# Decoder trunk on eight cores: the last block of each norm summed by TensorE alone, the next mixer's weight loads issued in a row, one transpose later, and a finer final norm

**Trace summary.** How to read it: one execution, slowest core, us unless ns; L and a number is a source line. 1 busy time by engine, 2 the same in 40 slices (tenths; PEclk the granted TensorE clock), 3 DMA queues, 4 the chain that set the end, 5 groups by cost and what they waited for, 6 DMA issues and landing times.

```text
span 2815.6 us, 50590 instructions; the slowest of 8 cores (2803.9 to 2815.6 us)
## 1 busy us (share of the span) xinstructions
PE 2705.1 (96%) x18416; PEld 1562.9 (56%) x18416; DVE 1447.7 (51%) x2442; ACT 975.9 (35%) x2084; POOL 472.0 (17%) x588
## 2 busy tenths in 40 slices
PE   5999999999999999999989899999999999999997
PEld 2557754555555555546545585546555555554563
DVE  5764435556454344563657553363664443545546
ACT  4312313563222022247533032147522211223473
POOL 0000003233000000141510001051510000003324
PEclk9999999999999999999999999999999999999998
DMA  8254340674334212338632517208644331214378
GB/s 211 34 101 69 64 81 16 103 130 95 69 65 76 41 31 46 52 56 143 128 70 42 112 33 121 38 16 143 108 94 83 53 63 32 47 33 78 59 132 201
DMA packets 78174, 223.20 MB, mean 79 GB/s; under 512 B 10384, under 2 KB 24336, under 8 KB 77744
## 3 DMA queue, kind: packets, MB, share of 16 engines
q0 software_dynamic: 50688, 181.43, 38.8%
q1 hardware_dynamic: 27248, 38.55, 4.7%
HBM read 383.82 MB, written 19.62 MB: 143 GB/s over the span
## 4 chain that ended last, share of the span: by engine, by line
PE 87%; DVE 5%; DMA 3%; ACT 2%; issue 2%; POOL 1%; SPq 0%; DVEq 0%; POOLq 0%; ACTq 0%
PE PSA L332 74%; PE PSA L496 4%; DVE H L1038 2%; PE PSA L592 2%; DMA TT<-cv 1%; PE PSA L353 1%; DMA XP<-xt 1%; PE PSA L603 1%; DMA WB<-wst 1%; PE PSA L616 1%; PE PSA L643 1%; DVE XP L1045 1%; PE PSA L427 1%; PE PSA L436 1%; ACT H L770 1%
## 5 line engine op out<-in xcount | busy, mean ns | idle before, releaser
L332 PE MATMUL PSA<-H,WB 128*128 128x416 bf16 (+2 forms) x8704 | 1598.1, 345 | 29.4 <-DMA WB<-wst 13.1
L332 PEld LDWEIGHTS PSA<-H,WB 128*128 128x128 bf16 x8704 | 851.8, 98 | 732.3 <-issue 49.4
L332 PE MATMUL PSA<-YA,WB 128*128 128x512 bf16 (+2 forms) x3328 | 683.2, 363 | 4.5 <-DVE YA L1153 3.8
L332 PEld LDWEIGHTS PSA<-YA,WB 128*128 128x128 bf16 x3328 | 321.2, 98 | 328.8 <-issue 7.9
L1359 POOL DMA_DIRECT2D WB<-wst x224 | 120.3, 541 | 1881.2 <-PE PSA L332 1531.4
L770 ACT ACTIVATE H<-XP 128x512 bf16<-128x512 f32 (+1 forms) x296 | 179.1, 619 | 314.8 <-DVE XP L1045 309.3
L1249 DVE TENSOR_TENSOR TT<-PSA,TT 128x416 f32<-128x416 f32 (+1 forms) x160 | 94.1, 588 | 314.9 <-PE PSA L332 314.1
L1045 DVE TENSOR_TENSOR XP<-PSA,XP 128x512 f32<-128x512 f32 x256 | 173.6, 686 | 160.0 <-PE PSA L332 159.7
L1038 DVE SCALAR_TENSOR_TENSOR H<-XP,GV,RS 128x512 bf16<-128x512 f32 x256 | 205.7, 855 | 79.4 <-ACT RS L765 79.4
L1390 POOL TENSOR_TENSOR SCX<-SCX,H 128x512 f32<-128x512 f32 x128 | 188.3, 1471 | 127.5 <-ACT H L770 126.0
L1297 DVE TENSOR_REDUCE MX<-PSA 128x2 f32<-128x512 f32 x128 | 82.5, 686 | 189.4 <-PE PSA L592 189.3
(11 more groups left out here) (131 smaller groups left out, 1943.6 us busy)
## 6 DMA issues: line engine op xcount, KB each, us to landing
WB<-wst POOLq DMA_DIRECT2D x216, 512.0 KB, 6.4
TT<-ckt POOLq DMA_DIRECT2D x64, 512.0 KB, 10.7
TT<-cv POOLq DMA_DIRECT2D x64, 512.0 KB, 16.8
XP<-xt SPq DMA_DIRECT2D x8, 1024.0 KB, 23.7
yt<-XP SPq DMA_DIRECT2D x4, 2048.0 KB, 9.0
TT<-memt SPq DMA_DIRECT2D x16, 128.0 KB, 4.0
nmk<-TT SPq DMA_DIRECT2D x16, 128.0 KB, 8.8
nmv<-TT SPq DMA_DIRECT2D x16, 128.0 KB, 11.4
```

The lines of the kernel that those rows point to most:

```text
L332: ins = pe.matmul(PSA[:, b, 0:m], lhsT=wv[:, kc, col0:col0 + 128], rhs=src[:, kc, t0:t0 + m], start=(kc == rows[0]), stop=(kc == rows[-1]))
```

**Starting point.**

| what | before |
|---|---|
| times of three runs, us | 2822.13, 3081.63, 3324.74 (median 3081.63) |
| the profiled execution's own time, us | 2817.18 |
| its span on the slowest core (all eight: 2803.9 to 2815.6), us | 2815.6 |
| TensorE matmul busy, us | 2705.1 (96%) |
| VectorE / ScalarE / GpSimd busy, us | 1447.7 / 975.9 / 472.0 |
| chain that ended last, by engine | TensorE 87%, VectorE 5%, DMA 3%, ScalarE 2%, issue 2%, GpSimd 1% |
| a store of 2 MB of the output, from issue to landing, us | 9.0 |

**Task.**

```python
for i in range(DEPTH):                       # DEPTH = 4, D_MODEL = 1024, SEQ = 2048
    hp = rms_norm(xp, norm_mix_g[i])
    if i % 2 == 0:
        op, buf_p, _ = pool_sgu_mixer(hp, zero_buf, 0, *prm)
    else:
        op, buf_p = short_conv_mixer(hp, zero_buf, w_in_c[j], conv_w[j], w_out_c[j])
    xp = xp + op
    kp, vp = memory_kv(mem_prompt, norm_mem_g[i], w_k[i], w_v[i])
    xp = xp + cross_attend(rms_norm(xp, norm_xattn_g[i]), kp, vp, w_q[i], w_o[i])
    # the samples (xs) go through the same layers beside it
y_prompt = rms_norm(xp, norm_final_g)        # x * rsqrt(mean(x * x) + EPS) * g
```

**Patch.** For block 3 of every norm GpSimd's additions go, and TensorE multiplies all eight squares by ones, each as it is ready. GpSimd issues the two loads of `w_q` that surrounded the addition, and the six first loads of the next mixer, without an addition between. The transposes of unit 15 (`turn(15)`) stand behind group 4 of block 2 instead of group 2. In the last norm, block 3 has its own row of reciprocal roots (`RS8`), block 2 is scaled one group at a time beside block 3's additions (four of eight) and the rest after them, and block 3 is stored in four pieces of 512 KB.

```diff
@@ -184,6 +184,8 @@
         STK = [tally("store_kv%d" % s, 16) for s in range(4)]
         STY = [tally("store_y%d" % s, 16) for s in range(2)]
 
+        STL = [tally("store_last%d" % s, 16) for s in range(4)]
+
         XP = sb("XP", [128, 8, NT], F32)
         H = sb("H", [128, 8, NT], BF16)
         YA = sb("YA", [128, 8, NT], BF16)
@@ -235,6 +237,7 @@
         SQA = SCXf[:, 0:512]
         SS, E64, P64 = SCXf[:, 0:128], SCXf[0:64, 128:384], SCXf[0:64, 384:512].bitcast(BF16)
         JK = TT[:, 0, :].bitcast(BF16)[:, 2080:3104].rearrange("p (a b) -> p a b", a=2)
+        RS8 = KT[:].rearrange("p a b -> p (a b)").bitcast(F32)[:, 0:512]
         EE = TB[:, 0, 0:2048].rearrange("p (u k m) -> p u k m", u=2, k=4)
         KV = [TT[:, k // 2, :].bitcast(BF16)[:, (k % 2) * 2048:(k % 2) * 2048 + 2048] for k in range(NKV)]
 
@@ -342,13 +345,14 @@
                 else:
                     own(b, AC, "ln", nn, bi)
                 GRP["ss", nn, bi] = b
-                if nn:
+                each = nn == 0 or bi == 3
+                if not each:
                     pe.wait_ge(*AC.at("sq", nn, bi))
-                added = nn and bi < 4
+                added = not each and bi < 4
                 if added:
                     pe.wait_ge(*PO.at("added", nn, bi))
                 for kc in (0, 1, 6, 7) if added else range(8):
-                    if nn == 0:
+                    if each:
                         pe.wait_ge(*AC.at("sq", nn, bi, kc))
                     ins = pe.matmul(PSA[:, b, 0:m], lhsT=onesb[:], rhs=H[:, kc, t0:t0 + m],
                                     start=(kc == 0), stop=(kc == 7))
@@ -723,7 +727,7 @@
                     out_group((i, 2), nxt, 2, fc, wo[fc // 2], None)
                     for s in values_of(16 + fc):
                         sample_mixed(s)
-                    if fc == 2:
+                    if fc == 4:
                         turn(15)
                 bs = acc(DV, "xs", i, 2)
                 GRP["xs", i, 2] = bs
@@ -755,9 +759,9 @@
 
         def scalar_engine(act):
             def rstd(nn, bi):
-                rs, n = (RSS[:], NS) if bi == 4 else (RS[:], 512)
+                rs, n = (RSS[:], NS) if bi == 4 else (RS8 if (nn, bi) == (8, 3) else RS[:], 512)
                 act.wait_ge(*MM.at("ss", nn, bi))
-                if 0 < bi < 4:
+                if 0 < bi < 4 and (nn, bi) != (8, 3):
                     act.wait_ge(*DV.at("h", nn, bi - 1, 7))
                 act.activation(out=rs, in_=PSA[:, GRP["ss", nn, bi], 0:n], func=AF.Ln, bias=EPSC[:, 0:1],
                                scale=1.0 / D).then_inc(*AC.inc("ln", nn, bi))
@@ -1030,7 +1034,7 @@
 
             def normed(nn, bi, kc0, kc1):
                 t0, n = BLK[bi]
-                rs = RSS[:] if bi == 4 else RS[:]
+                rs = RSS[:] if bi == 4 else RS8 if (nn, bi) == (8, 3) else RS[:]
                 if kc0 == 0:
                     dve.wait_ge(*AC.at("rs", nn, bi))
                 for kc in range(kc0, kc1):
@@ -1044,7 +1048,10 @@
                 dve.wait_ge(*MM.at("x", *name, fc, bi))
                 dve.tensor_tensor(out=XP[:, fc, t0:t0 + n], in0=PSA[:, b, 0:n], in1=XP[:, fc, t0:t0 + n],
                                   op=ALU.add).then_inc(*DV.inc("x", *name, fc, bi))
-                if 2 <= fc <= 5 and bi:
+                if (nn, bi) == (8, 3):
+                    if 3 <= fc <= 6:
+                        normed(nn, 2, fc - 3, fc - 2)
+                elif 2 <= fc <= 5 and bi:
                     normed(nn, bi - 1, 2 * fc - 4, 2 * fc - 2)
 
             def out_last(name, nn):
@@ -1052,6 +1059,8 @@
                 dve.tensor_tensor(out=XP[:, :, 2048:2064],
                                   in0=PSA[:, GRP["xs", *name], 0:128].rearrange("p (c s) -> p c s", c=8),
                                   in1=XP[:, :, 2048:2064], op=ALU.add).then_inc(*DV.inc("xs", *name))
+                if nn == 8:
+                    normed(nn, 2, 4, 8)
                 normed(nn, 3, 0, 8)
                 normed(nn, 4, 0, 8)
 
@@ -1407,10 +1416,8 @@
                                base=0, channel_multiplier=1).then_inc(*PO.inc("identb"))
             pool.wait_ge(*XL[0].at(0))
             weights(1)
-            pool.wait_ge(*XH[2].at(0))
-            weights(1)
-            pool.wait_ge(*XL[4].at(0))
-            weights(3)
+            pool.wait_ge(*XH[3].at(0))
+            weights(4)
             pool.wait_ge(*TL.at(0))
             for j in range(2):
                 ins = pool.affine_select(out=WT[:, j], in_=WST[:, j], pattern=[[0, 4], [1, 128]], compare_op=ALU.is_ge,
@@ -1427,9 +1434,7 @@
                     cache(i, 0, 6)
                 for bi in range(3):
                     add(nn, bi)
-                weights(1)
-                add(nn, 3)
-                weights(1)
+                weights(2)
                 cache(i, 6, 16)
                 weights(2)
                 cache(i, 16, 22)
@@ -1446,10 +1451,7 @@
                 add(nxt, 2)
                 weights(2)
                 if i + 1 < DEPTH:
-                    weights(1)
-                add(nxt, 3)
-                if i + 1 < DEPTH:
-                    weights(5)
+                    weights(6)
 
 
         def sync_engine(sp):
@@ -1504,7 +1506,7 @@
                     sp.dma_start(out=nsv_d[j], in_=NSV).then_inc(*STO.inc("nsv", j))
                     memory_store(i, 12, 16)
                 else:
-                    sp.wait_ge(*PO.at("added", 2 * i, 3))
+                    sp.wait_ge(*PO.at("added", 2 * i, 2))
                     sp.dma_start(out=SCX[:], in_=sconvt_d[j]).then_inc(*PL.inc(i))
                     sp.wait_ge(*MM.at("t", i - 1, 15))
                     memory_load(i)
@@ -1517,10 +1519,18 @@
                     sp.dma_start(out=cxs_d[j], in_=CXS[:]).then_inc(*STO.inc("cxs", j))
             for bi in range(5):
                 t0, n = BLK[bi]
+                if bi == 3:
+                    for k in range(4):
+                        sp.wait_ge(*DV.at("h", 8, 3, 2 * k + 1))
+                        sp.dma_start(out=yt_d[:, 2 * k:2 * k + 2, t0:t0 + n],
+                                     in_=XP[:, 2 * k:2 * k + 2, t0:t0 + n]).then_inc(*STL[k].inc(0))
+                    continue
                 sp.wait_ge(*DV.at("h", 8, bi, 7))
                 sp.dma_start(out=yt_d[:, :, t0:t0 + n], in_=XP[:, :, t0:t0 + n]).then_inc(*STY[bi % 2].inc(bi))
             sp.wait_ge(*STY[0].at(4))
-            sp.wait_ge(*STY[1].at(3))
+            sp.wait_ge(*STY[1].at(1))
+            for k in range(4):
+                sp.wait_ge(*STL[k].at(0))
             sp.wait_ge(*STO.at("cxs", 1))
             sp.wait_ge(*CP.at(3))
             for k in range(4):
```

**Effect.** About level: a run takes 0.17% less time than it did.

| | before | after |
|---|---|---|
| median of 21 runs, us | 2821.86 | 2817.73 |
| profiled execution, its own time, us | 2817.18 | 2820.8 |
| its span on the slowest core (all eight), us | 2815.6 (2803.9 to 2815.6) | 2819.2 (2797.3 to 2819.2) |
| VectorE / GpSimd busy, us | 1447.7 / 472.0 | 1434.6 / 396.2 |

The ratio is 0.9983, with a 95% interval of 0.9976 to 0.9991: 2 to 7 us less. Ratios and means are taken only where the cores kept their clock, since some executions of either kernel are some per cent longer as a whole. In a second measurement, on another chip, the same kernel came to 0.9988 (0.9977 to 0.9998). The profiled execution of after is by chance 3.6 us above that of before, so the two traces say where time went, not how much in all.

What follows compares the result with a forecast made beforehand. The prediction took TensorE, busy 96% of the span, to bound the kernel. Its terms, 6.0 - 1.4 - 4 - 3 = -2.4 us, gave 2815 us beside the profiled execution's 2817.2; the range was 2798 to 3085 us.

Steps and rivals of the forecast that it cites:

- Added matmuls, +6.0 us: TensorE's sums of block 3: seven norms get four more matmuls behind no other wait, 0.86 us each norm, +6.0 us.
- 1.4 us of GpSimd's wait: At the seams where TensorE waited for GpSimd: 4.0 us in all, 2.6 of them at the end, so -1.4 us.
- Early weight loads, -4 us at attention 1 into mixer 2: TensorE waited 6.8 us there for weights; the second load, issued earlier, still queues behind its neighbours: -4 us.
- The end, -3 us: Last eight scalings about 3 us earlier by filling VectorE's 5.33 us gap; four stores gain little more: -3 us in all.
- The moved transposes, 0: Moving the transposes of unit 15 removes no wait that the prediction saw: 0.

**Why the prediction was right in its direction and half the size.**

The forecast was 2.4 us less, 2815 us; measured were 2817.7 us at a ratio of 0.9983 (0.9976 to 0.9991), some 5 us less than before, and 0.9988 in a second measurement. One core of each pair of neighbours trails the other, and the slowest of these trailing cores sets the time. The main cause of the outcome is in two halves. As a mean over the trailing cores the end changed alone gave 1.7 us, all but the end gave 2.2 us, and the whole, on another chip, 3.9 us (each to some 0.5 us). In the traces the second half is what remains of gains at the starts of attentions 1 and 3 (1.5 us each) and at attention 1 into mixer 2 (2.6 to 4.1 us), after losses at the two other entries into a mixer (3.1 to 4.9 us each). Of these losses 3.4 us come from loads that the change sets free too early. That the forecast came as near as it did is partly luck: a cost that didn't arise, a gain that was given back and a loss that nobody foresaw cancel in part.

- **Added matmuls, +6.0 us, less 1.4 us of GpSimd's wait: mis-sized.** TensorE's busy time did rise by 5.9 us (2705.1 to 2711.0). But with the sums of norms 1 to 7 changed alone, the trailing cores lost only 0.2 us in the mean, and the loss of the early loads is in that figure. (The kernel's ratio there, 1.0009 with an interval to 1.0018, would by itself leave room for the 4.6 us.) The forecast counted GpSimd's share of the waits and left out VectorE's. At the start of attentions 1 and 3 TensorE had waited 1.84 us each for VectorE's additions, 3.7 us in all, and no longer does, although the sum there has eight matmuls instead of four (before, then after):

```profile
1251.97 3.61 PE L332 MATMUL PSA<-H,WB 128*128 128x512 bf16 x16 [1.84 <-DVE XP L1045]
1255.42 1.03 PE L353 MATMUL PSA<-H,onesb 128*128 128x512 bf16 x4
```

```profile
1257.28 3.61 PE L335 MATMUL PSA<-H,WB 128*128 128x512 bf16 x16
1260.73 1.89 PE L357 MATMUL PSA<-H,onesb 128*128 128x512 bf16 x8
```

  In the trace with the sums alone changed, attentions 1 and 3 start 1.5 us earlier for it and attentions 0 and 2 as before: 3.0 us less at these four, where the forecast's two terms give 2.0 us more (4 x 0.86 - 1.4). Added matmuls at these seams were paid out of the wait that stood there, not on top of it.
- **Why VectorE is freer.** Without GpSimd's additions beside them the scalings took 802 ns each instead of 855. In the trace of before, two scalings of which only the last 0.4 us ran beside an addition of GpSimd took 1.40 us, and the next pairs, with more of one beside them, 1.71 us:

```profile
2786.70 1.40 DVE L1038 SCALAR_TENSOR_TENSOR XP<-XP,GV,RS 128x512 f32<-128x512 f32 x2
...
2787.72 1.41 POOL L1390 TENSOR_TENSOR SCX<-SCX,H 128x512 f32<-128x512 f32 x1 [1.43 <-ACT H L770]
...
2788.63 1.71 DVE L1038 SCALAR_TENSOR_TENSOR XP<-XP,GV,RS 128x512 f32<-128x512 f32 x2
...
2789.64 1.71 POOL L1390 TENSOR_TENSOR SCX<-SCX,H 128x512 f32<-128x512 f32 x1 [0.52 <-ACT H L770]
```

  The Trainium skill, page "SBUF — State Buffer", section "Who interferes with whom", says that a VectorE instruction with two SBUF inputs contends with a GpSimd instruction that reads SBUF. By that the trace agrees in kind: the pair was 0.31 us longer.
- **Early weight loads, -4 us at attention 1 into mixer 2: right at that seam, but given back at others.** A leading core waited 1.43 us there instead of 6.97. Trailing cores waited 4.0 us instead of 6.3 in the mean (core 7 went from 2.19 + 4.62 to 1.52 + 3.26 us). With these loads held back in the changed kernel that wait came back (6.2 us), but the waits for weights at the entries into mixers 1 and 3 fell to 1.7 and 0.9 us, from 2.1 to 3.1 us each with the whole change, and the trailing cores ended as with the whole change (3.8 against 3.9 us below before, on two chips). On the cores that set the time the early loads gave nothing in sum that the runs can tell.
- **A term that was missing: the loads behind the addition.** The diff moves a wait of SyncE's queue from the last addition to the one before. That let the convolution's state and the memory tokens go 16.9 us earlier, 650.5 instead of 667.4 us, beside the weights of the last projection, whose three loads then landed after 8.3 to 13.5 us instead of 5.4 to 10.2. At attention 0 into mixer 1 the trailing cores waited 3.1 us for weights in the mean (core 7: 1.29 + 2.04 us) instead of 1.5. With only these loads held until the last square, the kernel took 0.9973 of before (0.9962 to 0.9984) against 0.9988 for the whole change on the same chip, 3.4 us less on the trailing cores. Some 2 to 3 us of loss at each of the two entries remain even then, and their cause stays open.
- **The end, -3 us: the mechanism was right, the size was 1.7.** The forecast was that the last scalings start 3 us earlier and that storing block 3 in four pieces gains little more, because block 2's store runs into them. After block 3's last addition the last scalings began 1.8 us earlier on the slowest core (4.5 instead of 6.2 us): VectorE's wait fell from 5.33 to 0.31 us, but 2.73 us of that gap went to block 2's rest. The four pieces gained nothing: from the start of the last scalings to the end it took 14.1 us before and after, since block 2's store now lies just ahead of them and the DMA engines still moved 389 GB/s at 2807 us and 380 at 2815. No run had the pieces alone.
- **The moved transposes, 0.** No run undid them alone, so this stays unproved. Nor do the runs part them from the order of the first loads and the earlier loads of the query weights: the sums alone and the end alone add up to -1.5 us on the trailing cores, and the whole change with only its mixer loads held gave -3.8. The 2.3 us between (to some 0.8 us) lie somewhere among these three, and were not settled.

The range reached up to 3085 us for the spread of before's times, which no part of the change had to do with; from the rows alone 2798 to 2830 would have held the result.

**What to carry to other kernels.**

When an instruction is removed, list everything that waited for it, on every queue: here the removal of an addition set loads free that nobody meant to move, and holding them again nearly doubled the gain. Where one core of a pair trails the other, read the waits on the core that trails, because a gain on the leading one is not in the time. Price added work at a seam against the wait that stands there, and ask which engine keeps that wait up. When a gap before the last step is to be filled with work, subtract that work from the gap: here 5 us of waiting became 1.8 us of time.

**What the runs showed of the hardware.**

One core of each neighbouring pair trails the other. In the kernel before it was by some 10 us (means over the runs: 2814.7 against 2805.4 us on one chip, 2817.1 against 2807.0 on another), and after by 15 (2813.2 against 2798.0). Which core of the pair trails differs from run to run, so it isn't the work of a given core. In the trace of after the trailing cores are those that wait for weights at the projections (L335; L332 in before): 8.0 to 14.4 us on cores 1, 2, 4 and 7, and 1.4 to 4.0 us on the leading ones; in that of before all eight waited 11.1 to 16.6 us. The Trainium skill, page "Trainium Architecture — The Big Picture", section "The hierarchy (trn2)", has two cores on one HBM stack, NC0 with NC1 and so on; the pairs in the spans are these. Why one core keeps its lag was not tried.
